# Prompt attention units: score, distance, slope and the row's extremum in one VectorE instruction for each quarter, with queries divided by their slope

## The chip, the core and the metric

One core of a Trainium2 chip runs the whole program once. The metric is the device time of one execution in microseconds (us), as the median of several. Engines work side by side and meet through semaphores: TensorE (PE) multiplies, VectorE (DVE) and ScalarE (ACT) read its PSUM banks, GpSimd (POOL) works in SBUF, and SyncE (SP) issues most of the DMAs. Everything here is float32.

## What is computed

Two decoder layers for 256 prompt tokens and 8 x 4 sample tokens. Layer 0 mixes tokens with a state-space model, layer 1 with sparse attention in three branches: compressed keys, selected blocks and a sliding window. Each of the 12 heads subtracts a distance penalty with its own slope:

```python
def alibi_slopes():
    h = jnp.arange(NSA_HEADS, dtype=F32) + 1.0
    return jnp.exp2(-8.0 * h / NSA_HEADS).reshape(NSA_KV_HEADS, NSA_GROUP)

def masked_softmax(s, mask):
    s = jnp.where(mask, s, NEG)
    p = jnp.exp(s - jnp.max(s, axis=-1, keepdims=True)) * mask
    return p / jnp.maximum(jnp.sum(p, axis=-1, keepdims=True), 1e-30)

# each branch, here the window
s = (jnp.einsum('bqhgd,bkhd->bqhgk', q, kv[..., 0, :]).astype(F32) * SCALE
     - slopes[None, :, :, None] * dist.astype(F32)[:, None, None, :])
p = masked_softmax(s, mask[:, None, None, :])
```

For the prompt, 256 tokens are fewer than the window and fewer than the selected blocks hold, so both branches are plain causal attention over all prompt keys.

## The kernel before

Activations lie feature by token: a tile is 128 features by 288 tokens (T: 256 prompt, 32 sample). Weights come in slabs through three buffers. The program is written out for each engine in its own order (`block.tensor`, `block.vector`, `block.scalar`, `block.gpsimd`, `block.sync`), and the engines meet at semaphores. The class `Banks` counts, for each PSUM bank, how often it was filled and given back: `take` waits for a filling, `give` returns the bank, `wait_given` waits until it was returned. `Chain` counts VectorE's own steps; `ch.step` is an instruction with a wait for it behind.

**Layer 1's input product** runs 18 tiles in the order of `IN_ORDER[1]`. VectorE scales each tile out of its bank (`in_evac`, L1665), by 0.125 for the query tiles (m < 6) and the memory queries. Between the tiles TensorE does other work (`beside_in`): compressed prompt keys, their scores (L893), gates (L913), the sample rows' gates (`row_gates`, L920), window scores of the samples (L937). On VectorE `prompt_cmp_scored` adds slope times distance to the compressed scores, 12 heads in 12 instructions over two token halves of 15 columns (L1858), takes the negative maxima (L1866), subtracts them (L1867); ScalarE takes the exponential (L1414), turns the samples' memory output (L1276) and then computes the gates (L1417, L1418).

**The unit loop** follows. A unit is a pair of heads of the prompt in one of two branches, 12 units in all, in SBUF buffers `SU[n % 3]`. Its scores have 384 columns a head: a quarter of 128 (the first 128 tokens see 128 keys) and one of 256 (the other 128 tokens see 256 keys), for each of two heads. In turn n:

- TensorE computes the scores of unit n + 1 (L1025), one share of page scores for the sample rows (`page_scores(n // 3, n % 3)`, L1068), turns the weights of unit n - 1 (L1036), multiplies those of unit n - 2 with the values (L1049 to L1056), and in turns 3 to 7 turns a part of the samples' window weights (L1079, L1081).
- VectorE adds the distances and takes the maxima (`unit_max(n)`, L1984 to L1989), normalises unit n - 1 (`unit_prob`, L2000 to L2008) and adds distances to the page scores (L1993). Turn 0 adds a maximum over the window rows (L2021), turn 2 their normalisation (L2031).
- ScalarE takes four exponentials with their sums (L1445) and copies what was turned (L1389).

The key pages of the samples lie in two buffers and come in four chunks of 3 shares of page scores. SyncE issues one half of the transfers and GpSimd the other (L412), chunk c + 2 once the last share of chunk c was computed (`banks.take(eng, ("sk", c - 2, H - 1))`). Each queue reads the page numbers of a chunk ahead of that wait (L388). Behind chunk 3 SyncE reads the page numbers of three samples' values (L395), issues the window values (L2188), then the value pages of samples 2, 4, 5 and 7 (L416), each behind a wait for its buffer (`wait_value_slot`); GpSimd does those of samples 0, 1, 3 and 6. After the loop VectorE finishes the selected blocks of the samples; their L2041 is already an instruction that adds, and takes a maximum along the row, in one (`tensor_tensor_reduce`, with its maximum read out behind it):

```python
ch.step(V.tensor_tensor_reduce(blk, blk, mask, 1.0, NEWMAX[:, h:h + 1], ALU.add, ALU.max, NS[:, h:h + 1]))
```

TensorE multiplies the window values and the value pages (L1115), and then come the output product (L509) and the feed-forward part (L731, L771). The constants of layer 1 come in one transfer (`cst2_in`, L2166), which SyncE issues ahead of the output slabs of layer 0's feed-forward part.

## Time and profile before

| | us |
|---|---|
| median of 3 runs | 1156.15 |
| lowest and highest | 1154.6, 1156.6 |
| profiled execution | 1155.58 |
| its span | 1153.9 |
| TensorE busy | 1079.0 (94%) |
| VectorE busy | 364.9 (32%) |
| ScalarE busy | 201.8 (17%) |
| GpSimd busy | 245.1 (21%) |

The span is what the profile shows from the first instruction to the last; 1.68 us of the execution lie around it. A busy share is an average over stages with different limits. The unit loop is the stretch from about 720 to 778 us, the value pages end at about 840, and the rest is the output product and the feed-forward part.

### The profile page before, as it was taken

What the parts mean: (1) busy time and instruction counts of PE and PEld (TensorE: products, weight loads), DVE (VectorE), ACT (ScalarE), POOL (GpSimd) and SP (SyncE); (2) the same over time, 40 slices, a digit from 0 to 9 for tenths busy, and PEclk for the clock granted to TensorE, in tenths of its full rate; (3) what the DMA queues carried; (4) which work ended last, traced back from release to release, by engine and by line L of the source; (5) the groups of instructions that cost most, each with busy time, mean ns of one, the idle gap of its engine ahead of it and who ended that gap; (6) DMA issues with size and microseconds to landing.
All of it is one profiled execution on the core that took longest, in us unless ns stands there. A gap on an engine that the chain in (4) does not pass through costs nothing.

```text
span 1153.9 us, 16960 instructions
## 1 busy us (share of the span) xinstructions
PE 1079.0 (94%) x6364; PEld 790.5 (69%) x6364; DVE 364.9 (32%) x783; ACT 201.8 (17%) x496; POOL 245.1 (21%) x314
## 2 busy tenths in 40 slices
PE   6999999999989999999999999785588999999996
PEld 5766666666767777777786776344466777777774
DVE  5629766630142111100023135895014211110002
ACT  3420001002231000010013132664013100000000
POOL 0608756730001101100000022257300110110000
PEclk9999999999989999999999999897698999999998
DMA  8827333431425656675343246368822444343431
GB/s 324 354 76 259 115 110 114 124 93 37 154 73 183 250 204 224 243 280 201 127 170 128 74 143 197 111 178 314 278 74 74 145 146 133 125 144 101 142 134 66
DMA packets 59118, 185.20 MB, mean 160 GB/s; under 512 B 8609, under 2 KB 39586, under 8 KB 48418
## 3 DMA queue, kind: packets, MB, share of 16 engines
q1 hardware_dynamic: 52322, 165.28, 41.3%
q0 software_dynamic: 6144, 12.59, 3.5%
q10 hardware_dynamic: 576, 6.29, 1.4%
q8 instruction: 50, 0.82, 0.3%
q14 instruction: 26, 0.21, 0.1%
HBM read 180.35 MB, written 10.02 MB: 165 GB/s over the span
## 4 chain that ended last, share of the span: by engine, by line
PE 87%; SPq 6%; issue 3%; DVE 2%; DMA 1%; ACT 0%; DVEq 0%
PE banks L731 30%; PE banks L509 16%; PE banks L771 15%; PE banks L707 15%; SPq L416 3%; PE banks L529 3%; SPq L412 2%; PE banks L677 1%; SPq L395 1%; PE banks L1115 1%; PE banks L690 1%; PE banks L575 1%; PE banks L863 1%; PE banks L484 1%; DMA slabs<-in_w 1%
## 5 line engine op out<-in xcount | busy, mean ns | idle before, releaser
L731 PE MATMUL banks<-normed,slabs 128*128 128x288 f32 x1408 | 347.1, 410 | 9.1 <-ACT normed L1224 9.1
L731 PEld LDWEIGHTS banks<-normed,slabs 128*128 128x128 f32 x1408 | 270.5, 192 | 85.5 <-issue 10.0
L771 PE MATMUL banks<-hidden,slabs 128*128 128x288 f32 x704 | 171.2, 406 | 1.5 <-issue 1.5
L707 PE MATMUL banks<-arena,phase 128*128 128x384 f32 x512 | 170.7, 490 | 0.0
L771 PEld LDWEIGHTS banks<-hidden,slabs 128*128 128x128 f32 x704 | 133.6, 190 | 39.1 <-issue 2.4
L707 PEld LDWEIGHTS banks<-arena,phase 128*128 128x128 f32 x512 | 95.5, 190 | 63.2 <-issue 0.2
L1520 POOL TENSOR_TENSOR projected<-projected,rstd 128x288 f32<-128x288 f32 x44 | 34.9, 793 | 440.8 <-ACT projected L1291 440.8
L509 PE MATMUL banks<-normed,slabs 128*128 128x288 f32 (+1 forms) x416 | 107.7, 411 | 1.2 <-ACT normed L1224 1.2
L509 PEld LDWEIGHTS banks<-normed,slabs 128*128 128x128 f32 (+1 forms) x416 | 75.5, 187 | 26.3 <-ACT normed L1224 3.2
L1606 DVE TENSOR_TENSOR normed<-normed 128x288 f32<-128x288 f32 x24 | 11.0, 459 | 199.0 <-ACT normed L1284 199.0
L1291 ACT ACTIVATE projected<-projected 128x288 f32<-128x288 f32 x44 | 19.5, 443 | 281.4 <-DVE projected L1653 281.4
L509 PE MATMUL banks<-mixed,slabs 128*128 128x288 f32 x256 | 64.2, 414 | 1.5 <-DVE mixed L2071 1.5
L1658 DVE TENSOR_TENSOR hidden<-projected,banks 128x288 f32<-128x288 f32 x44 | 20.0, 455 | 138.8 <-PE banks L731 130.0
L1653 DVE TENSOR_TENSOR projected<-banks,rstd 128x288 f32<-128x288 f32 x44 | 20.1, 457 | 127.8 <-PE banks L731 127.7
L509 PEld LDWEIGHTS banks<-mixed,slabs 128*128 128x128 f32 x256 | 49.6, 194 | 15.6 <-issue 1.6
L1284 ACT ACTIVATE normed<-banks 128x288 f32<-128x288 f32 x32 | 13.2, 411 | 251.3 <-PE banks L771 164.3
L412 POOL DMA_DIRECT2D arena<-in_slck x64 | 33.7, 527 | 101.3 <-PE banks L608 56.8
L529 PE MATMUL banks<-slabs,mixed 128*128 128x256 f32 x128 | 30.1, 397 | 8.8 <-DMA slabs<-in_w 8.8
L1614 DVE RECIPROCAL rstd<-rstd 128x288 f32<-128x288 f32 x8 | 15.6, 1954 | 63.0 <-ACT rstd L1215 63.0
L1561 POOL TENSOR_TENSOR phase_small<-normed,phase 128x512 f32<-128x512 f32 (+1 forms) x15 | 17.1, 1142 | 86.7 <-DVE normed L1799 57.6
L529 PEld LDWEIGHTS banks<-slabs,mixed 128*128 128x128 f32 x128 | 25.6, 201 | 12.7 <-issue 8.8
L1115 PE MATMUL banks<-arena,hidden 128*32 128x128 f32 (+1 forms) x256 | 15.4, 288 | 14.4 <-DMA phase<-in_slcv 8.9
(300 smaller groups left out, 1060.9 us busy)
## 6 DMA issues: line engine op xcount, KB each, us to landing
slabs<-in_wfi SPq DMA_DIRECT2D x44, 1024.0 KB, 4.9
slabs<-in_w SPq DMA_DIRECT2D x25, 1024.0 KB, 4.8
arena<-in_cmp SPq DMA_DIRECT2D x128, 192.0 KB, 2.8
slabs<-in_wfo SPq DMA_DIRECT2D x32, 704.0 KB, 4.0
arena<-in_slck POOLq DMA_DIRECT2D x64, 96.0 KB, 3.1
arena<-in_slck SPq DMA_DIRECT2D x64, 96.0 KB, 3.4
out_win_old<-in_winold SPq DMA_DIRECT2D x8, 762.0 KB, 6.4
arena<-in_slcv SPq DMA_DIRECT2D x48, 96.0 KB, 4.2
```

What stands on the lines that cost most here:

```text
L412: eng.dma_start(AR[lo:lo + 64, a:a + 384], page(slck_in, r)).then_inc(kpage_loaded[c % 2][parity], 16)
L416: eng.dma_start(VAL[b][:, 192 * n:192 * n + 192], page(slcv_in, r)).then_inc(vpage_loaded[b], 16)
L509: ins = nc.tensor.matmul(BK[b][0:n_out, 0:T], wt[:, k, c * P:c * P + n_out], rhs[:, k, :], start=(k == 0), stop=(k == kc - 1))
L529: ins = nc.tensor.matmul(BK[b][:, 0:256], MEMT[:, k, t * P:t * P + P], wt[:, k, :], start=(k == 0), stop=(k == KC - 1))
L707: ins = nc.tensor.matmul(out.rearrange("p h (g s) -> p h g s", s=8), W1S[:, c, a, j, :], PG[b % 2][:, :, c * 8 + j, :, :].rearrange("p g h ...
L731: return nc.tensor.matmul(BK[2 * (u % SLOTS) + c][:, 0:T], wt[:, k, c * P:c * P + P], Hn[:, k, :], start=(k == 0), stop=(k == KC - 1), ski ...
L771: ins = nc.tensor.matmul(BK[b][:, 0:T], wt[:, k, :], HD[:, 11 * kh + k, :], start=(kh + k == 0), stop=(kh * 11 + k == 21))
L1115: ins = nc.tensor.matmul(BK[6 + f][32 * q:32 * q + 32, c:c + n], probs[:, 48 * b + a:48 * b + a + 32], values(b)[:, c:c + n], start=first ...
L1291: A(z, z, ACT.Silu).then_inc(silu_done, 1)
L1520: tt(z, z, RST[:, :], ALU.mult).then_inc(up_done, 1)
L1653: banks.give(tt(z, BK[2 * (u % SLOTS)][:, 0:T], RST[:, :], ALU.mult), key)
L1658: banks.give(tt(HD[:, u, :], z, BK[2 * (u % SLOTS) + 1][:, 0:T], ALU.mult), up)
```

## The change

The query tiles are scaled by 0.125 divided by the slope of their head, for the prompt columns alone, from a new constant `qs` (one column for each of 6 tiles; a tile holds two heads); the 32 sample columns are scaled by 0.125 in an instruction of their own. The scores then are those of before divided by the slope, and (score + distance) x slope is the biased score. In `unit_max` each quarter of the scores is one `tensor_tensor_reduce`: the sum with the distances, times minus the slope, and the minimum along the row, written as the bias of the exponential; ScalarE takes the exponential with scale -1. The two separate sums and the two reductions go, and the semaphore `u_max` with them: ScalarE waits until both banks of the unit are given back, which the second quarters do. The two first quarters are followed by a wait for both. In `prompt_cmp_scored` the 12 sums become `tensor_tensor_reduce` too; their maxima are written to `CMX` and then overwritten by the reduction that stays.

```diff
--- before.py
+++ after.py
@@ -64,7 +64,7 @@
 C1 = {"ident": (0, 128), "ones": (128, 256), "tau": (256, 320), "halfpi": (320, 321), "eps": (321, 322)}
 C1N = 322
 _c2 = [("causal", 384), ("cmask_d", 30), ("cmask_m", 30), ("cmp_d", NCMP), ("win_d", WIN), ("new_d", 32),
-       ("slope", 3), ("gsel", 4), ("same", 128), ("spread", 128)]
+       ("slope", 3), ("qs", 6), ("gsel", 4), ("same", 128), ("spread", 128)]
 C2, _at = {}, 0
 for _n, _w in _c2:
     C2[_n] = (_at, _at + _w)
@@ -191,7 +191,7 @@
         AR = sb("arena", 12288)
         KV = sb("cmp_kv", NPG * H * 64)
         U = sb("phase", 8704)
-        XT = sb("phase_small", 2530)
+        XT = sb("phase_small", 2536)
         CS = sb("cst1", C1N)
         PRM = sb("params", PRN)
         SP5 = sb("s5_small", 13 * SC)
@@ -289,8 +289,8 @@
         QBD = U[:, 8288:8672].rearrange("p (b h r) -> p b h r", b=4, h=H)
         Q0 = W_[:, 2592:2976].rearrange("p (h r) -> p h r", h=H)
         VN = Hn_[:, 768:1152].rearrange("p (j e) -> p j e", e=64)
-        PC = XT[:, 2146:2530].rearrange("p (h n) -> p h n", h=H)
-        PCT = XT[:, 2146:2530]
+        PC = XT[:, 2152:2536].rearrange("p (h n) -> p h n", h=H)
+        PCT = XT[:, 2152:2536]
         PTN = Hn_[:, 1536:1920]
         PTNW = W_[:, 3072:3456]
         GT = HID[:, 6200:6236].rearrange("p (n g) -> p n g", g=G)
@@ -348,7 +348,7 @@
         win_used, cmp_used = sem("window_values_used"), sem("compressed_values_used")
         kv_stored, kd_done, pair_used = sem("kv_stored"), sem("prompt_keys_copied"), sem("pair_values_used")
         cp_scored, cp_exp, cp_prob = sem("prompt_cmp_scored"), sem("prompt_cmp_exp"), sem("prompt_cmp_prob")
-        u_max, u_exp, u_prob = sem("unit_max"), sem("unit_exp"), sem("unit_prob")
+        u_exp, u_prob = sem("unit_exp"), sem("unit_prob")
         u_weight = sem("unit_weights")
         qbd_done, q_done = sem("sample_query_blocks"), sem("sample_queries")
         sc_max, sc_exp, sc_prob = sem("sample_cmp_max"), sem("sample_cmp_exp"), sem("sample_cmp_prob")
@@ -1437,12 +1437,13 @@
 
             for n in range(14):
                 if n < 12:
-                    act.wait_ge(u_max, n + 1)
+                    for par in range(2):
+                        banks.wait_given(act, ("us", n, par))
                     for par in range(2):
                         for t in range(2):
                             s = SU[n % 3][:, par, P * t:P * t + P * (t + 1)]
                             j = 2 * t + par
-                            ins = A(s, s, ACT.Exp, bias=NM[n % 2][:, j:j + 1], accum_out=RS[n % 2][:, j:j + 1])
+                            ins = A(s, s, ACT.Exp, bias=NM[n % 2][:, j:j + 1], scale=-1.0, accum_out=RS[n % 2][:, j:j + 1])
                     ins.then_inc(u_exp, 1)
                 if n == 1:
                     row_exp(lambda h: SW[:, h, :], 3, sw_max, 1, sw_exp)
@@ -1661,8 +1662,13 @@
                 key = ("in", 1, m)
                 banks.take(dve, key)
                 src = BK[banks.uses[key][0]]
-                if m < 17:
-                    ins = stt(Z[:, m, :], src[:, 0:T], 0.125 if m < 6 or m >= 15 else 1.0, RST[:, :], ALU.mult, ALU.mult)
+                if m < 6:
+
+                    dve.wait_ge(cst2_loaded, 16)
+                    ch.step(stt(Z[:, m, 0:TP], src[:, 0:TP], c2("qs")[:, m:m + 1], RST[:, 0:TP], ALU.mult, ALU.mult))
+                    ins = stt(Z[:, m, TP:T], src[:, TP:T], 0.125, RST[:, TP:T], ALU.mult, ALU.mult)
+                elif m < 17:
+                    ins = stt(Z[:, m, :], src[:, 0:T], 0.125 if m >= 15 else 1.0, RST[:, :], ALU.mult, ALU.mult)
                 else:
                     ins = tt(GZ[0:36, :], src[0:36, 0:T], RST[0:36, :], ALU.mult)
                 banks.give(ins, key)
@@ -1855,7 +1861,9 @@
                     for h in range(H):
                         for gg in range(2):
                             hd = 4 * h + par + 2 * gg
-                            ins = stt(SCP[:, :, hd, :], cd, slopes[hd], v[:, :, h, gg, :], ALU.mult, ALU.add)
+                            n = 6 * par + 2 * h + gg
+                            ins = V.tensor_tensor_reduce(SCP[:, :, hd, :], v[:, :, h, gg, :], cd, slopes[hd], NEG, ALU.add, ALU.max,
+                                                         CMX[:, n:n + 1])
                             if h * 2 + gg < 5:
                                 ch.tick(ins)
                             else:
@@ -1979,14 +1987,21 @@
                 if n >= 3:
                     for par in range(2):
                         banks.take(dve, ("ut", n - 3, par))
-                for par in range(2):
-                    banks.take(dve, ("us", n, par))
-                    banks.give(stt(s[:, par, :], c2("causal"), slopes[4 * h + 2 * gg + par], BK[2 * (n % 2) + par][:, 0:3 * P],
-                                   ALU.mult, ALU.add), ("us", n, par))
-                for par in range(2):
-                    banks.wait_given(dve, ("us", n, par))
-                ch.step(V.tensor_reduce(NM[n % 2][:, 0:2], s[:, :, 0:P], AX_X, ALU.max, negate=True))
-                V.tensor_reduce(NM[n % 2][:, 2:4], s[:, :, P:3 * P], AX_X, ALU.max, negate=True).then_inc(u_max, 1)
+
+                for t in range(2):
+                    for par in range(2):
+                        if t == 0:
+                            banks.take(dve, ("us", n, par))
+                        a, b = P * t, P * t + P * (t + 1)
+                        ins = V.tensor_tensor_reduce(s[:, par, a:b], BK[2 * (n % 2) + par][:, a:b], c2("causal")[:, a:b],
+                                                     -slopes[4 * h + 2 * gg + par], -NEG, ALU.add, ALU.min,
+                                                     NM[n % 2][:, 2 * t + par:2 * t + par + 1])
+                        if t:
+                            banks.give(ins, ("us", n, par))
+                        else:
+                            ch.tick(ins)
+                    if t == 0:
+                        ch.sync()
 
             def page_scores_out(c, h):
                 banks.take(dve, ("sk", c, h))
@@ -2240,6 +2255,8 @@
     put("new_d", np.where((bt // 4 == q // 16) & (bt % 4 <= t), bt % 4 - t, NEG))
     slopes = np.exp2(-8.0 * (np.arange(12) + 1.0) / 12).reshape(H, G)
     put("slope", slopes[:, g[:, 0]].T)
+    flat = slopes.reshape(-1)
+    put("qs", 0.125 / np.where(q < 64, flat[None, 0::2], flat[None, 1::2]))
     put("gsel", g == np.arange(4)[None, :])
     put("same", (q // 16 == q.T // 16) & (q % 4 == q.T % 4))
     sp = np.zeros((P, P), f)
```

## Rows read from the trace of the kernel before

**Rows 1.** The page's part 4: the chain that ended last, by engine
```profile
PE 87%; SPq 6%; issue 3%; DVE 2%; DMA 1%; ACT 0%; DVEq 0%
```

**Rows 2.** Stages: length, busy PE, PEld, DVE, ACT, POOL, clock, DMA share, GB/s
```profile
750.00:775.00 25.00, 22.89 (x191) 11.25 (x189) 22.80 (x63) 17.43 (x61) 17.25 (x32) 1.00 0.61 184
...
800.00:825.00 25.00, 11.48 (x291) 10.20 (x291) 3.06 (x6) 3.16 (x5) 13.86 (x26) 0.66 0.96 311
```

**Rows 3.** Chain in order of time, 733 to 778 us: start, length, what
```profile
733.67 0.50 SPq L412
...
744.30 0.29 SPq L388
...
750.16 0.56 SPq L412
...
760.84 0.31 SPq L395
...
777.22 0.35 SPq L2188
```

**Rows 4.** TensorE's timeline: start, length, instructions, [idle before, who ended it]
```profile
728.81 1.54 PE L1036 MATMUL banks<-cst,hidden 128*128 128x128 f32 x6 [2.33 <-DVE hidden L2008]
...
731.87 1.59 PE L1068 MATMUL banks<-arena,phase 128*32 128x512 f32 x8
733.38 0.87 PE L1036 MATMUL banks<-cst,hidden 128*128 128x128 f32 x6
...
748.53 1.06 PE L1068 MATMUL banks<-arena,phase 128*32 128x512 f32 x8
...
773.94 1.06 PE L1068 MATMUL banks<-arena,phase 128*32 128x512 f32 x8
```

**Rows 5.** The same chain, 825 us to the end of the output product
```profile
825.28 1.85 DMA phase<-in_slcv
827.27 4.45 PE banks L1115 x99
...
842.12 32.96 PE banks L509 x128
```

**Rows 6.** VectorE's timeline, the maxima of unit 1 and what follows
```profile
725.17 1.01 DVE L1984 SCALAR_TENSOR_TENSOR hidden<-phase_small,banks 128x384 f32<-128x384 f32 x2
726.29 0.42 DVE L1988 TENSOR_REDUCE stats<-hidden 128x2 f32<-128x256 f32 x1
726.74 0.69 DVE L1989 TENSOR_REDUCE stats<-hidden 128x2 f32<-128x512 f32 x1
727.35 0.17 DVE L2000 RECIPROCAL cmp_hidden<-stats 128x4 f32<-128x4 f32 x1
```

**Rows 7.** VectorE's timeline, a fused sum and maximum (L2041)
```profile
777.79 2.35 DVE L2041 CUSTOM_DVE_ANT_1 phase<-phase,cmp_hidden 128x2048 f32<-128x2048 f32 x1
780.06 0.08 DVE L2041 DVE_READ_ACCUMULATOR2_ANT stats<- 128x1 f32 x1
780.18 0.15 DVE L2042 TENSOR_SCALAR stats<-stats 128x1 f32<-128x1 f32 x1
```

**Rows 8.** Timelines of VectorE, ScalarE, TensorE around the prompt's compressed scores
```profile
683.85 1.24 DVE L1858 SCALAR_TENSOR_TENSOR params<-phase_small,banks 128x30 f32<-128x30 f32 x12 [4.31 <-PE banks L893]
...
688.27 0.81 ACT L1276 ACTIVATE mixed<-banks 64x32 f32<-64x32 f32 x4 [1.42 <-PE banks L618]
...
690.51 0.17 ACT L1418 ACTIVATE cmp_hidden<-banks 32x36 f32<-32x36 f32 x1
...
693.31 0.41 PE L920 MATMUL banks<-cmp_hidden,phase_small 32*128 32x36 f32 x2
```

**Rows 9.** L1665: idle time of VectorE ahead of it (us, times)
```profile
  PE banks L509: 45.0, 14
```

**Rows 10.** TensorE's single microseconds: length, busy, clock, DMA share, GB/s
```profile
726.00:727.00 1.00, 0.48 (x4) 0.57 0.00 0
...
733.00:734.00 1.00, 1.00 (x10) 1.00 0.00 0
```

## The prediction

> **What bounds the kernel now.** I read the chain of work that ended last first: the tensor engine carries 87% of it, the queue that issues SyncE's DMAs 6%, the vector engine 2% [rows 1]. VectorE can only matter where it stands on that chain, so the next view is the busy time by stage. In the stretch with the 12 prompt units VectorE works 22.80 of 25 us, and that is where the change acts; in the one with the selected blocks' values it works 3.06, and the DMA engines are 96% busy [rows 2]. A saturated VectorE invites the sum "12 units times the saving". The chain in order of time says otherwise. From 733.67 us on SyncE's queue has no free moment [rows 3]: it issues the 16 key transfers of chunk 2 (733.67), reads the 16 page numbers of chunk 3 (744.30 on), issues its transfers (750.16), reads 48 page numbers for the values (760.84 on) and issues the window values at 777.22. That order is the queue's own pace. What each step waits for is a product that TensorE finished before: the last scores of chunk 1 (unit 5) run from 748.53 for 1.06 us, to 749.59; a release takes some 0.2 us (for unit 2 the product ends at 731.87 + 1.59 = 733.46 and the queue moves at 733.67), so the queue could have moved at 749.80 and moved at 750.16: slack 0.36 us [rows 3, 4]. The last page scores are there by 773.94 + 1.06 = 775.0 [rows 4], well before 777.77, when the first value transfer goes. Then the same queue goes on with the values, and the last of them starts at 825.28 to land; TensorE begins with them at 827.27, the output product follows at 842.12, and from there TensorE is the chain to the end, with nothing of the change in it [rows 5, 1].
>
> So the loop hangs on the end by one thread: how early **unit 2's** page scores are done (733.46), as that starts SyncE's queue. Before them stand, on VectorE, the maxima of units 0 and 1 and the weights of unit 0; TensorE turns unit 0 at 728.81, after 2.33 us of waiting for VectorE's L2008, then issues the scores of unit 3 and the page scores in order [rows 4].
>
> **The unit's maxima.** Now: two sums of 384 columns out of PSUM (L1984), a wait, a reduction of 256 (L1988), one of 512 (L1989). Unit 1: from 725.17 to the next instruction at 727.35, 2.18 us [rows 6]. Then: four fused instructions, two of 128 and two of 256 columns, each with its accumulator read, and one wait between the pairs. The trace has one fused instruction of this kind, L2041 on 2048 columns: 2.35 us, its read 2.27 us after its start (780.06 - 777.79), 0.08 long, the next instruction, behind a wait, at +2.39 [rows 7]. At VectorE's pace in these rows (L1989 against L1988: 256 more columns in 0.27 us, 1.04 ns a column) 2048 columns are 2.13 us, so a fused instruction with its read costs 0.14 + 0.08 = 0.22 us beyond its columns, 0.26 with a wait. The unit then costs 768 columns = 0.80, 4 x 0.22 = 0.88, a wait 0.04: **1.72 us, a saving of 0.46**. Bounds: if nothing overlaps, each has its whole duration, 0.22 beyond its columns, its read of 0.08 and a gap of 0.04 (4 x 0.34 + 0.80 = 2.16), and the saving is 0.02; if a fused instruction costs no more than L1984's second one adds (the pair takes 1.01 us for durations of 0.55, so 0.46 for 384 columns, 0.06 beyond them [rows 6]) it is 2.18 - 0.80 - 0.24 - 0.04 = 1.10. I take 0.46, as L2041 is the same instruction; only its PSUM input isn't shown, and L1984's PSUM input costs nothing that can be seen in 0.46.
> A rule that speaks against the change is weighed here. The pair of L1984 overlaps by 0.09 us [rows 6]. The Trainium skill ("VectorE: DVE Perf Modes", The DRAIN you can't avoid) says that an instruction cannot issue before the one ahead has emptied the pipe, and its rules for kernel authors say not to fuse for speed but to keep the number of operations small. Here the number rises, from 4 to 8 with the reads. By that rule the saving would be about that of the lower bound, 0.02, and the end would not move; this trace speaks for overlap.
>
> What of it reaches the end: two maxima stand before unit 2's page scores, so 2 x 0.46 = **0.92 us** earlier. Three stand before those of unit 5 (units 3 to 5 carry window transposes, and TensorE runs there in its own order), which moves them 1.4 us: still in time, so SyncE keeps its own pace. The other ten maxima save 4.6 us of VectorE that end as idle time: every later consumer of the loop (value pages, window values) waits for the queue. GpSimd's queue follows unit 5 and moves by more than SyncE's. ScalarE's start of a unit moves with the maxima, and its wait for two banks instead of one semaphore has VectorE's last instruction behind it as before; the bank is given back 0.5 us later within a unit, for scores due a whole unit later.
>
> **The evacuations** of query tiles (L1665, m < 6): six of 0.46 us become 256 columns and 32 columns with a wait between. By the 30-column rows (0.18 us alone, 0.10 in a row: 12 in 1.24 [rows 8]) that is 0.1 to 0.25 us more each. VectorE waits 45.0 us for TensorE over 14 of the 17 tiles of that line [rows 9]: nothing on the path. The new wait for the constants stands for a transfer that SyncE issues (L2166) ahead of layer 0's 16 feed-forward output slabs, all of which TensorE has used up by then. Dividing the queries by their slope is in that same instruction, and the constants grow by 6 columns of a transfer: nothing.
>
> **The prompt's compressed scores** (L1858): 12 sums of 30 columns, 1.24 us together, become 12 fused ones at 0.03 + 0.22 = 0.25: 3.0 us, and the reduction behind them (L1866) stays. That is 1.8 us more (-0.1 to 3.2, by the bounds of 0.06 and 0.34 beyond the columns of each). Who waits: ScalarE's exponential (L1414), then the gates, which end at 690.51 + 0.17 = 690.68, and TensorE takes the row gates at 693.31: 2.6 us; in between ScalarE waits 1.42 us for TensorE (L1276), which absorbs as much. Cover 4.0 us, cost nothing; if the cover is gone, what exceeds it goes one for one to the end of the input product [rows 8].
>
> **Sum.** Profiled execution: 1155.58 us, span 1153.9, 1.68 around it; 1155.58 - 0.92 = 1154.66. The median shown is 1156.15, 0.57 above the profiled one; the forecast in its terms is 1156.15 - 0.92 = **1155.2 us**.
>
> **Rivals.** (1) The clock follows. It falls to 0.57 of full in 726 to 727 us and is back at 1.00 in 733 to 734 [rows 10], so at the 1.2 GHz level while TensorE does unit 0's transposes to unit 2's page scores (6 transposes in 1.54, against 0.87 at full clock [rows 4]). Before it fell TensorE had been idle for most of 722.4 to 728.8; both gaps shrink, by 0.46 each. If it no longer falls, that stretch (4.65 us) gives back up to 1.8 us more, and the unit 5 product becomes the limit: it moves 1.4 + 0.6 (VectorE's wait at 733.5 goes too) on top of its slack 0.36, 2.4 us in all: 1153.8. Against it: most of that idle time stays. (2) All 12 units count: the queue would have to wait for the loop, 12 x 0.46 = 5.5, so 1150.6. Against it: SyncE's rows without a gap. (3) Slower: the fixed cost of a fused instruction out of PSUM is what decides; from 0.34 us ((2.18 - 0.80 - 0.04) / 4) on, a unit loses. At 0.5 a unit takes 2.84, 0.66 more: 1.3 us at unit 2, and the last page scores come 7.9 us later, 782.9, where the queue wants them at 777.77 + 1.3: 3.8 more; the 12 small ones then take 6.4 instead of 1.24, 5.1 against a cover of 4.0: 1.1 more. Sum 6.2: 1162.4. Against it: 0.22 in L2041. (4) The change doesn't do what it says: four fused instructions with reads cost as much as the four now (lower bound), 1156.2.
>
> **Chances.** Forecast 0.68; clock 0.10; all units 0.07; slower 0.06; no saving 0.09. Measurement tells about 0.2%, 2.3 us: the clock case lies on that line and is split, the second is clearly faster, and 0.03 goes to unforeseen shifts of the clock (first output product at 842, window values at 788) on the fast side, 0.02 on the slow side. Faster 0.16, within 0.2% 0.76, slower 0.08. The range takes in the bounds 0.02 and 1.10 (1156.1 to 1154.0), the clock case at 1153.8 and a spread of a microsecond as the three times show (1154.6 to 1156.6): 1152.8 to 1157.1.
>
> **What would show it.** Right: 8 instructions in about 1.7 us per unit; TensorE's first transposes near 727.9; SyncE's chunk 2 at about 732.7 and the window values at about 776.3; GpSimd's chunk 3 earlier by more than that; idle time of VectorE in the loop up by 4 us or more. Wrong: SyncE's queue with a gap before chunk 3 (then the loop does bound it), a fused instruction with more than 0.3 us of fixed cost, TensorE waiting at L920, or the clock at 1.00 through 726 to 733.

## Result and profile after

| | before | after |
|---|---|---|
| median of 22 (us) | 1155.56 | 1152.99 |
| lowest and highest | 1152.72, 1159.07 | 1149.6, 1155.87 |
| profiled execution | 1155.58 | 1154.98 |
| its span | 1153.9 | 1153.3 |

The ratio is 0.9976 (95%: 0.9968 to 0.9985): 0.24% or 2.8 us faster (1.7 to 3.7) by the ratio, 2.6 by the medians. That is just over the 0.2% that a measurement tells. The absolute time lies inside the predicted range, but the change was forecast at 0.92 us, so its size was missed by about three times.

The profiled executions differ by 0.6 us only. The loop starts 1.9 us later in that of after (722.20 against 720.30), with the row gates (L920) later by the same 1.90. That isn't the change: in two more profiles of before the loop starts at 721.85 and 721.97, in two of after at 721.77 and 721.56. So times inside the loop are given below from the first maximum of unit 0.

The page of after, part 1 (busy time of each engine) and part 4, the chain by engine:

```profile
PE 1076.6 (93%) x6364; PEld 792.0 (69%) x6364; DVE 356.2 (31%) x849; ACT 201.1 (17%) x496; POOL 244.1 (21%) x314
...
PE 85%; SPq 7%; issue 3%; DVE 3%; DMA 1%; ACT 1%; DVEq 0%
```

The two stages by windows (columns as in [rows 2]):

```profile
750.00:775.00 25.00, 21.95 (x185) 11.11 (x178) 18.62 (x84) 16.91 (x61) 16.36 (x31) 1.00 0.64 191
800.00:825.00 25.00, 12.00 (x291) 10.72 (x291) 2.82 (x5) 3.16 (x5) 12.50 (x24) 0.72 0.96 307
```

VectorE works 4.2 us less in the 25 us of the loop (22.80 before, [rows 2]) and the chain keeps its make-up: TensorE, then SyncE's queue (87% and 6% before, [rows 1]). VectorE's timeline of after, unit 1 (answers to [rows 6]):

```profile
726.14 0.28 DVE L1996 CUSTOM_DVE_ANT_0 hidden<-banks,phase_small 128x128 f32<-128x128 f32 x1
726.35 0.09 DVE L1996 DVE_READ_ACCUMULATOR2_ANT stats<- 128x1 f32 x1
726.35 0.29 DVE L1996 CUSTOM_DVE_ANT_0 hidden<-banks,phase_small 128x128 f32<-128x128 f32 x1
726.56 0.08 DVE L1996 DVE_READ_ACCUMULATOR2_ANT stats<- 128x1 f32 x1
726.68 0.42 DVE L1996 CUSTOM_DVE_ANT_0 hidden<-banks,phase_small 128x256 f32<-128x256 f32 x1
727.03 0.08 DVE L1996 DVE_READ_ACCUMULATOR2_ANT stats<- 128x1 f32 x1
727.03 0.42 DVE L1996 CUSTOM_DVE_ANT_0 hidden<-banks,phase_small 128x256 f32<-128x256 f32 x1
727.37 0.08 DVE L1996 DVE_READ_ACCUMULATOR2_ANT stats<- 128x1 f32 x1
727.37 0.17 DVE L2015 RECIPROCAL cmp_hidden<-stats 128x4 f32<-128x4 f32 x1
```

Eight instructions from 726.14 to 727.37: 1.23 us, against 2.18. Look at equal start times: the accumulator read and the instruction behind it start together (726.35, 727.03, 727.37). A fused instruction of 128 columns costs 0.21 from start to start, one of 256 costs 0.35 or 0.34; at 1.04 ns a column that leaves 0.08 beyond the columns. The wait between the pairs shows as 0.12 (726.56 to 726.68).

The prompt's compressed scores, VectorE of after, first and last of 12 fused and what follows, then TensorE's row gates (answers to [rows 8]):

```profile
685.80 0.19 DVE L1865 CUSTOM_DVE_ANT_0 params<-banks,phase_small 128x30 f32<-128x30 f32 x1 [4.36 <-PE banks L893]
...
687.12 0.19 DVE L1865 CUSTOM_DVE_ANT_0 params<-banks,phase_small 128x30 f32<-128x30 f32 x1
687.23 0.08 DVE L1865 DVE_READ_ACCUMULATOR2_ANT cmp_hidden<- 128x1 f32 x1
687.45 0.53 DVE L1874 TENSOR_REDUCE cmp_hidden<-params 128x24 f32<-128x360 f32 x1
```
```profile
695.21 0.41 PE L920 MATMUL banks<-cmp_hidden,phase_small 32*128 32x36 f32 x2
```

Start to start is 0.12 us here ((687.12 - 685.80) / 11), and the step to the reduction takes 1.65 against 1.37 before: 0.28 more. The chain of after in order of time, the loop (answers to [rows 3]):

```profile
728.84 1.54 PE banks L1036 x6
730.38 1.58 PE banks L1025 x8
731.97 1.21 PE banks L1068 x8
733.34 0.50 SPq L412
...
750.54 0.56 SPq L412
...
778.15 0.35 SPq L2203
```

SyncE's queue again follows unit 2's page scores by 0.2 us (733.34), and again goes from chunk to chunk without waiting for a score. Its pace isn't quite fixed, though: single transfers of 0.49 us took 1.18 and 1.04 in this profile (at 743.43 and 760.68) and 1.58 in the second profile of after. TensorE's timeline of after (answers to [rows 4]):

```profile
731.89 1.23 PE L1068 MATMUL banks<-arena,phase 128*32 128x512 f32 x8
...
764.58 1.06 PE L1068 MATMUL banks<-arena,phase 128*32 128x512 f32 x8 [2.44 <-DMA arena<-in_slck]
```

The last row is new: in unit 9 TensorE waits 2.44 us for the key pages of chunk 3 (1.52 and 2.07 in two more profiles of after, never in three of before). At that place the loop has become faster than the queues that feed it. TensorE's clock by single microseconds (answers to [rows 10]) and the chain's end (answers to [rows 5]), both of after:

```profile
727.00:728.00 1.00, 0.34 (x4) 1.00 0.00 0
728.00:729.00 1.00, 0.16 (x1) 0.93 0.03 8
729.00:730.00 1.00, 1.00 (x6) 0.50 0.00 0
...
733.00:734.00 1.00, 1.00 (x12) 1.00 0.00 0
```
```profile
825.24 3.22 DMA phase<-in_slcv
828.59 3.65 PE banks L1115 x99
835.21 5.33 PE banks L1115 x100
843.44 31.28 PE banks L509 x128
```

The clock still falls to the 1.2 GHz level some 6 us into the loop, behind idle time of TensorE, as before. In the profile of after shown here it is back sooner: unit 2's page scores take 1.23 us here, 1.59 in that of before and 1.93 in the four repeats of the table below. Three profiles of each kernel, with the loop's first maximum as zero (us, in the order of this document's profile, then the repeats):

| event | before | after | means |
|---|---|---|---|
| SyncE issues chunk 2 | 13.37, 13.71, 13.71 | 11.14, 11.84, 11.84 | -2.0 |
| SyncE issues chunk 3 | 29.86, 30.2, 30.2 | 28.34, 28.33, 28.33 | -1.8 |
| window values issued | 56.92, 57.24, 57.25 | 55.95, 56.47, 55.38 | -1.2 |
| SyncE's last value page issued | 105.31, 105.47, 105.33 | 103.37, 103.87, 103.19 | -1.9 |
| output product starts | 121.82, 121.84, 121.32 | 121.24, 120.48, 119.55 | -1.2 |
| its length | 32.96, 31.28, 31.28 | 31.28, 31.27, 31.28 | -0.6 |
| end of the span | 433.6, 431.45, 431.23 | 431.1, 430.23, 428.24 | -2.2 |

The repeats are the cleaner comparison for chunk 2, as their clocks are alike there: 13.71 against 11.84 in both pairs, 1.87 us. Not all of what the queue gains arrives: the last value page is 1.9 us earlier, the output product only 1.2. Another 1.0 us of the 2.2 at the end lies behind that, 0.6 of it in one slow output product of before.

### The profile page after: what moved, and what is told of

Its sections match the earlier page's. It is cut to its first block, busy times and chain, and to the rows that moved or that the text cites. A ratio compares the mean times of both kernels' runs of the same rounds, so it can differ in the third digit from the quotient of the medians.

```text
span 1153.3 us, 17032 instructions
## 1 busy us (share of the span) xinstructions
PE 1076.6 (93%) x6364; PEld 792.0 (69%) x6364; DVE 356.2 (31%) x849; ACT 201.1 (17%) x496; POOL 244.1 (21%) x314
## 4 chain that ended last, share of the span: by engine, by line
PE 85%; SPq 7%; issue 3%; DVE 3%; DMA 1%; ACT 1%; DVEq 0%
PE banks L731 30%; PE banks L509 15%; PE banks L771 15%; PE banks L707 13%; SPq L416 3%; PE banks L529 3%; SPq L412 2%; SPq L395 1%; PE banks L677 1%; PE banks L1115 1%; PE banks L690 1%; PE banks L575 1%; SPq L2154 1%; PE banks L863 1%; DMA slabs<-in_w 1%
## 5 line engine op out<-in xcount | busy, mean ns | idle before, releaser
L509 PEld LDWEIGHTS banks<-mixed,slabs 128*128 128x128 f32 x256 | 48.6, 190 | 14.9 <-issue 1.6
```

The lines of the kernel that those rows point to most:

```text
L509: ins = nc.tensor.matmul(BK[b][0:n_out, 0:T], wt[:, k, c * P:c * P + n_out], rhs[:, k, :], start=(k == 0), stop=(k == kc - 1))
```

## Experiments

**After and before again,** unchanged, each with an interval of its own against before.

> The changed kernel again, beside the three others on the same chip. Theory A (two units ahead of unit 2's page scores start SyncE's queue earlier, and a unit saves 2.18 - 1.23 = 0.95 us instead of 0.46): 1.9 to 2.3 us faster than before. In its profile the time from the loop's first unit instruction to SyncE's first transfer of chunk 2 is 11.1 us (13.4 before), and to the window values about 54.8 (56.9 before). Theory B (the gain comes from TensorE's clock, at whatever place it happens to be faster): the same total, but these two distances need not move by the same amount.

> The kernel before once more, for a second profile. In the first, TensorE's clock was at 0.50 when the output product of layer 1 began, and it took 32.96 us; in four profiles with a fast start of the loop (the changed kernel twice, two fused units, dummies) 31.28, in that with ten fused units 32.74. Theory A2 (the place of the product in the clock's ups and downs follows from how early SyncE's values land, so the gain is 1.5 to 1.9 us of chain plus 1.5 of clock): 32.7 to 33 again, loop start to SyncE's chunk 2 13.4, window values 56.9. Chance: 31.28 at least now and then, and the rest as in the first.

Measured: after 0.9973 (0.9964 to 0.9983), before 1.0001 (0.9986 to 1.0017). The gain comes back. Chunk 2 went 11.84 us after the loop's start (11.1 expected), the window values at 56.47 (54.8 expected). A single execution more of each (after 1151.46, before 1154.94 us) gave the third profiles of the table:

> The changed kernel, one more profile. So far the last value transfer was issued 103.4 and 103.9 us after the loop's start, against 105.3 and 105.5 before, and the output product took 31.28 us in both. If the last landing carries the gain: 103.4 to 104.0 again. If the output product's clock is chance: 32.7 to 33.0 can occur here too.

> The kernel before, a third profile: last value transfer issued 105.2 to 105.6 us after the loop's start. The output product took 32.96 and 31.28 so far: if the slow start of it belongs to this kernel it is the slow one at least as often as not; if it is chance, either.

The idea that a slow first stretch of the output product (32.96) belongs to before isn't borne out: it is there in one of three profiles of before, in none of three of after, and again in four of the kernels below, three of them with fused units (32.74, 32.85 and 33.04). At these counts that can be chance.

**Units 0 and 1 alone, and the ten others alone.** The change for some pairs of units (0 and 1, or 2 to 11), the form of before for the rest:

```diff
+FUSED = [0]                      # the other kernel: [1, 2, 3, 4, 5]
+if n // 2 not in FUSED:
+    for par in range(2):
+        banks.take(dve, ("us", n, par))
+        banks.give(stt(s[:, par, :], c2("causal"), slopes[...], BK[...][:, 0:3 * P], ALU.mult, ALU.add), ("us", n, par))
+    ...
+    ch.step(V.tensor_reduce(NM[n % 2][:, 0:2], s[:, :, 0:P], AX_X, ALU.max, negate=True))
+    V.tensor_reduce(NM[n % 2][:, 2:4], s[:, :, P:3 * P], AX_X, ALU.max, negate=True).then_inc(u_max, 1)
+    return
```

> Only units 0 and 1 take the fused form; units 2 to 11 and 10 of the 12 compressed-score instructions are as before. Theory A: the whole gain, 1.9 to 2.3 us faster than before, level with the changed kernel within 0.5 us; loop start to SyncE's chunk 2 11.1 us. Rival, all units count: a sixth of the gain, 0.4 us. Theory B (clock): chunk 2 as in the changed kernel, as the gaps of TensorE are the same up to unit 2; a second fall of the clock at unit 2's transposes comes back, as there only two savings stand before it, and the total is about a microsecond smaller.

> Only units 2 to 11 take the fused form; units 0 and 1 as before. Theory A: no gain, within 0.5 us of before, although VectorE is about 9.5 us less busy in the loop; loop start to SyncE's chunk 2 13.4 us as before; VectorE and TensorE wait longer in turns 4 to 9. Rival, all units count: five sixths of the gain, 2.1 us faster.

Measured: units 0 and 1 alone 0.9978 (0.9966 to 0.9989), the ten others 1.0002 (0.9992 to 1.0012). Two units give the whole gain. The ten give none that can be measured (at most 0.9 us by the interval), although VectorE ends the loop earlier with them (53.98 us after its start, 57.49 before). Their SyncE events are those of before (chunk 2 at 13.71, last value page at 105.51). The ten-unit kernel also carries the split evacuations of 6 tiles and 10 of 12 fused compressed scores, so it shows that the part ahead of the loop costs nothing measurable: at most 1.4 us by the interval, if the ten units give nothing.

**TensorE's clock in turns 0 and 1 of before.** Ten extra products into a free bank keep TensorE busy where it waited; nothing is left out. They also make TensorE's program longer by ten products, which matters below.

```diff
                 if n < 12:
                     page_scores(n // H, n % H)
+                for _ in range({0: 6, 1: 4}.get(n, 0)):
+                    nc.tensor.matmul(BK[6][:, 0:T], ones, X[:, 0, :], start=True, stop=True)
```

> The kernel before, with dummy products of 288 columns on TensorE in the two gaps where it waits: 6 behind unit 0's page scores, 4 behind those of turn 1, into a bank that nobody reads. They leave nothing out. Clock theory: the granted clock stays at 1.00 from 722 to 733 us of before's timeline, the stretch from unit 0's transposes to unit 2's page scores takes 2.8 to 3.0 us instead of 4.65, SyncE's chunk 2 starts up to 1.8 us earlier, and the whole is 1.0 to 1.8 us faster (1.0 if unit 5's scores then hold the queue). If the clock has no part in it: no change; if the dummies run into the work behind them: up to 0.5 slower.

Measured: 0.9971 (0.9959 to 0.9982), 3.3 us by the medians. TensorE's single microseconds of that kernel (length, busy, clock, DMA share, GB/s):

```profile
728.00:729.00 1.00, 1.00 (x5) 1.00 0.00 0
729.00:730.00 1.00, 1.00 (x5) 1.00 0.00 0
730.00:731.00 1.00, 0.78 (x7) 1.00 0.00 0
```

The engine stays at the 2.4 GHz level, and SyncE's chunk 2 goes at 11.45, 2.1 us earlier than before. Chunk 3 however goes at 29.64, 0.3 us behind GpSimd's (29.31), which moves when unit 5's scores end: VectorE still has its old pace there, and those scores now hold the queue. The last value page is even issued 0.7 us later than before (106.09). So the time didn't come along the path that I followed. It came behind the values: from the second pair's values to the output product it is 12.0 us, against 13.8 to 14.9 in the three profiles of before, and the product takes 31.28. Two chains in order of time show where, before and then with the ten products ("issue" is time in which TensorE waits for nothing that the profile shows):

```profile
827.27 4.45 PE banks L1115 x99
831.72 2.17 issue
833.89 2.84 PE banks L1115 x64
836.73 1.17 issue
837.89 1.32 PE banks L1115 x32
```
```profile
829.69 6.39 PE banks L1117 x207
836.08 0.99 issue
837.07 1.70 PE banks L1117 x65
```

Both do the same 272 matmul records. TensorE stands still for 3.3 us among them before (3.1 and 2.2 in the other two profiles, 2.9 in the mean) and for 1.0 with the ten products, so some 1.9 of the 2.4 us are this idle time; the clock is at the 1.2 GHz level for 4.0 to 5.3 us of the stretch in all four. The pause has a fixed place in TensorE's program: behind the 99th record, and often once more behind the 227th, in each of the 13 profiles without extra products. With extra products there is one pause of over 0.2 us: behind the 211th record with 8 of them, the 207th with 10 and the 199th with 14, two records earlier than the 227th for each added product. So this part of the gain goes with where the added instructions shift the pause, not with the clock. The trace's DMA records of the queue that the page calls "instruction" (q8) fit: in before its transfers start at 815.1, 831.6 and 835.5 us, the second where the pause begins; with the ten products at 814.1, 819.0 and 834.9, so one of them already falls into TensorE's wait for the values. No run varies this alone.

**TensorE's clock behind the values.** Fourteen such products after the first pair of values, on before:

```diff
                 banks.filled(ins, f"so{f}")
+                if f == 0:
+                    for _ in range(14):
+                        nc.tensor.matmul(BK[5][:, 0:T], ones, X[:, 0, :], start=True, stop=True)
```

> The kernel before, with 14 dummy products of 288 columns on TensorE behind the first four samples' value products, where it waits 9 us for the last values, into a bank that nobody reads. They leave nothing out. If the clock is what costs there: the second four samples' products take about 2 us less and the output product 31.28 instead of 32.96, 3 to 4 us faster in all, with the transfers where they were. If only the time of the last landing counts: no change. Theory A has nothing against either; it prices only what stands ahead of the landing.

Measured: 0.999 (0.9979 to 1.0002): not told from no change. Its chain at the end:

```profile
829.80 2.22 DMA phase<-in_slcv
832.15 4.38 PE banks L1115 x199
838.80 1.86 PE banks L1115 x60
843.57 32.97 PE banks L509 x128
```

From the second pair's values to the output product it is 11.4 us, about 3 less than before, but SyncE's last value page came 3 us later (108.33), and the product began in the slow clock again (32.97). TensorE runs these value products wholly at the 2.4 GHz level (granted clock 1.00 from 823.5 to 844.0 us), with a pause of 2.3 us among them, so here it is the clock that shortens the stretch. Two changes that cancel, in one profile; why the pages came later is open.

**SyncE's page numbers ahead, on before.** The thread says that the queue's own work, not VectorE, spaces the loop's end. So the numbers of two samples' values are read where SyncE waits anyway, ahead of chunk 2, and the third's behind the window values:

```diff
             sp.dma_start(kv_out, Z_[:, 6 * T:15 * T]).then_inc(kv_stored, 16)
+            numbers = {b: value_numbers(SP, b) for b in (2, 4)}
             load_key_pages(sp, SP, 2, 0)
             load_key_pages(sp, SP, 3, 0)
-            numbers = {b: value_numbers(SP, b) for b in (2, 4, 5)}
             banks.take(sp, ("sk", 2, H - 1))
             sp.dma_start(AR[:, 0:6144], winv_in).then_inc(winv_loaded, 16)
+            numbers[5] = value_numbers(SP, 5)
```

> The kernel before, with SyncE reading the page numbers of two samples' values (32 of 48) before its transfers of chunk 2, in its idle time from 717 to 733 us, and the third's after the window values. Theory A (SyncE's own pace from chunk 2 on sets the end): the window values start at about 763 instead of 777.2, samples' values from 775, the last of SyncE's values about 6 us earlier; GpSimd's last values (819 + 3.5) then set the end: 4 us faster, 1152. Rival (TensorE's clock and the loop itself set it): within 1 us of before.

Measured: 0.996 (0.9945 to 0.9975), -4.6 us by the ratio (-2.9 to -6.4). SyncE's timeline of that kernel:

```profile
735.21 27.17 SPq L412 DMA_DIRECT2D arena<-in_slck  x32
764.39 0.35 SPq L2188 DMA_DIRECT2D arena<-in_winv  x1
776.74 24.19 SPq L416 DMA_DIRECT2D arena<-in_slcv  x32
```

The window values go 2 us behind chunk 3 instead of 16, at 42.68 instead of 57.1, the last value page 5.8 us earlier (99.53), and the end follows, with every instruction of VectorE as before. Moving register reads on a queue brought 4.6 us where the change brought 2.8; the intervals overlap a little.

**The same on both queues, on after and on before.** GpSimd too reads the numbers of its first two samples ahead of its chunk 2:

```diff
             for c in range(4):
+                if c == 2:
+                    early = {b: value_numbers(POOL, b) for b in (0, 1)}
                 load_key_pages(pool, POOL, c, 1)
```

> The changed kernel, with the page numbers read ahead on both queues (two samples' on SyncE as in the run above, two on GpSimd in its idle time ahead of chunk 2). Theory A: with both queues off the path the loop's own end counts, and with it all 12 savings; values of sample 0 start 5 us earlier, those of 1 and 2 at 51 us after the loop's start, the last lands some 7 us earlier than in the changed kernel (5 to 9, as the DMA engines are 96% busy there): 1146. Rival (the DMA engines hold it already): 0 to 2 us faster than the changed kernel.

> The kernel before with the page numbers read ahead on both queues, to stand beside the changed kernel with the same (0.994 of before). In that one's profile unit 9's scores wait 4.9 us for the key pages of chunk 3, so the loop is again held by the queues. Theory A: the queues' start at unit 2's scores still counts, so this is 1.9 us behind it: 0.9955 to 0.996 of before. Rival (with the queues relieved all 12 savings count): 6 us or more behind it, level with before.

Measured: on after 0.994 (0.9927 to 0.9953), on before 0.9929 (0.9913 to 0.9946), each against before. I had expected 1146 us for after (measured 1149.61) and before some 1.9 us behind it; the two can't be told apart, and what the change gave is no longer seen. The chain of after with both, in order of time, and TensorE's wait in unit 9 there:

```profile
718.18 0.36 SPq L2201
718.58 0.31 SPq L395
...
733.90 0.30 SPq L388
735.40 0.50 SPq L412
```
```profile
768.08 1.93 PE L1068 MATMUL banks<-arena,phase 128*32 128x512 f32 x8 [4.94 <-DMA arena<-in_slck]
```

SyncE stores keys and values at 718.18 and then reads numbers until 735.2: it is still reading when unit 2's scores are there, so chunk 2 goes at 12.91 (13.23 on before). The same reads that saved time behind chunk 3 now stand on the thread ahead of chunk 2, and later TensorE waits 4.94 us for key pages. That is not all: by these two profiles the last value page is even issued 1.1 us later on after (98.69 against 97.55 by its start), which no run explains.

**Those reads earlier still.** Two kernels move them ahead of the wait for the input product's tiles and the store, on before and on after; a third adds the products in turns 0 and 1 (5 and 3 of them). A fourth had those products without the earlier reads.

```diff
             load_key_pages(sp, SP, 1, 0)
+            numbers = {b: value_numbers(SP, b) for b in (2, 4)}
             for m in range(6, 15):
                 banks.wait_given(sp, ("in", 1, m))
```

> The changed kernel, page numbers ahead on both queues, and 5 and 3 dummy products in TensorE's gaps of turns 0 and 1. Theory A: unit 2's scores come some 2 us earlier, the queues start earlier, and unit 5's scores then hold the next chunk, so 1 to 2 us faster than without the dummies: 0.992 to 0.993 of before. Rival (the dummies' gain in the kernel before was only the later clock's luck): level with the version without them, 0.994.

> The kernel before with the page numbers read ahead on both queues as above, but SyncE's two samples ahead of the kv store, so that the queue is ready some 11 us before unit 2's scores are done. Theory A: chunk 2 starts 13.7 us after the loop's start, by unit 2's scores; level with the version above within 0.7 us: 0.993.

> The same with the changed kernel. In the version above SyncE was still reading numbers until 12.9 us after the loop's start, so the change could bring its queue only 0.3 us. Theory A (unit 2's scores start the queue and two savings stand ahead of them): chunk 2 now starts at 11.8, 1.9 us earlier than in the kernel before with the same, and the whole is 1 to 2 us faster than that: 0.9915. Rival (with the numbers ahead something else holds the end): level with it.

> The same, with 5 and 3 dummy products in TensorE's gaps of turns 0 and 1. Theory A: chunk 2 starts at about 10 us; unit 5's scores hold chunk 3; a further 0.5 to 1.5 us: 0.990 to 0.991. Rival: level with the one without dummies.

| kernel | chunk 2 at | last value page at | ratio to before (95%) |
|---|---|---|---|
| on before, early reads | 13.42 | 97.61 | 0.9935 (0.9916 to 0.9953) |
| on after, early reads | 11.84 | 95.99 | 0.9927 (0.9908 to 0.9945) |
| on after, early reads and products | 10.05 | 93.48 | 0.9892 (0.9873 to 0.9911) |
| on after, products, reads not so early | 12.91 | 100.45 | 0.9913 (0.9892 to 0.9934) |

With the reads out of the way the change is visible in the profile again: chunk 2 and the last value page 1.6 us earlier each. The end isn't: in these profiles it comes 0.4 us later on after, as the output product takes 32.85 us there and 31.28 on before. The medians (1148.19 and 1147.0) differ by 1.2 us, which the intervals don't resolve, so the rival of this run (something else holds the end) isn't out. With the products too, the kernel takes 1143.87 us against 1155.89 of before on the same chip: 1.1% faster, the best version found, although its output product began in the slow clock too (33.04 us). How much of the gain is chunk 2 and how much the shorter pause among the value products (1.7 us here, 2.7 without the products) isn't separated. In the fourth the products shorten nothing at chunk 2 (12.91 as without them), as SyncE was the late one; its gain over the kernel without them, 0.9913 against 0.9940, is not resolved, as the intervals just overlap; there too the pause is shorter (0.6 us against 2.2).

## Why the prediction was right and wrong

**The bound and the place: right.** The loop hangs on the end by unit 2's page scores and SyncE's queue. Units 0 and 1 alone give 0.9978, the ten others 1.0002, and the queue's own work, moved, gives 0.996. The rival of all 12 units (1150.6) falls by the same run. What the thread doesn't carry is its last part: from the last value page to the output product 0.7 us of the gain is lost in the means, and the pause of TensorE in that stretch (2.0 to 3.3 us without extra products) was in no term of the sum.

**The size of a unit's saving: wrong, and this is the step that failed.** I wrote that a fused instruction with its read costs 0.22 us beyond its columns and that a unit saves 0.46. It costs 0.08, and a unit saves 2.18 - 1.23 = 0.95, inside the bounds of 0.02 to 1.10 and near the upper one. The working shows where it goes: 4 x (0.22 - 0.08) = 0.56 less for the instructions, the one wait 0.12 instead of 0.04, so 0.48 less than the 1.72. L2041, my source, is a step: the instruction behind it waits for the read. In the unit nothing waits for one, and the read of 0.08 lies beside the next instruction. My pace was a little off as well: 0.27 us for 256 columns is 1.05 ns, not 1.04, and by 1.05 L2041's cost beyond its columns comes out at 0.19, still far from 0.08. I had the bound from L1984's overlapping pair, 0.06 beyond the columns, in hand and chose the row with the same opcode over the row with the same situation.

The rule that I weighed, of the Trainium skill ("VectorE: DVE Perf Modes", The DRAIN you can't avoid), that an instruction can't issue before the one ahead has left the pipe, would have given 0.02. This trace shows otherwise for this sequence: the 256 columns at 726.68 last 0.42, and two instructions start at 0.35. The same section of the Trainium skill also says that a next operation that is not held starts earlier, which I left out; the trace agrees that it can. The advice of the Trainium skill to keep the number of operations small (Rules for kernel authors of the same page) would have kept the slower form here: eight instructions take 1.23, the four of before 2.18, as they go over 768 columns instead of 1536.

**Twice the saving: right up to the queue.** 2 x 0.95 = 1.9, and SyncE's chunk 2 moved by 2.0, its last value page by 1.9 in the means of three profiles. The output product moved by 1.2, the end by 2.2 in them and by 2.6 in the medians (2.8 by the ratio). That 1.9 and 2.2 lie so close is in part luck: 0.7 is lost ahead of the output product and 1.0 won behind its start, of which 0.6 is the slow product in one profile of before (1.7 in that one). The 0.3 to 0.9 us beyond 1.9 lie within the interval (1.7 to 3.7) and aren't explained. The absolute time (1152.99) lies inside the range by 0.2 us only; that it does owes to the range's width and not to the 0.92.

**SyncE's slack of 0.36 for unit 5: right.** GpSimd's chunk 3, which follows unit 5 directly, moved by 3.2 us (30.03 to 26.79; 3.0 in the means of three profiles, where three units save 2.85), and SyncE, at its own pace, went 0.9 to 1.6 us behind it. The clock experiment is the counter-proof: with unit 2 early and unit 5 not, the queue did wait.

**Ahead of the loop: right in the result, too high in the term.** The compressed scores cost 0.28 us more, not 1.8, for the same reason of the overlapped reads; hidden either way, as no cover was used up. The ten-unit kernel bounds the lot at 1.4 us. Evacuations: 256 and 32 columns take 0.48 and 0.19 us, and TensorE waits for them 0.4 us once, as before.

**The clock rival: its condition did not come, its price was about right.** The clock fell in all three profiles of after. Where it was held up by other means, chunk 2 went 2.1 us earlier (I had said up to 1.8 for that stretch) and unit 5 became the limit, as the rival said. What it didn't foresee is that the kernel would gain 3.3 us all the same, behind the values, and there mostly by a shorter pause of TensorE (1.0 us against 2.9). That the change's own gain comes from the clock is out: in the repeats, where the clock is low for 6.8 us in both kernels and unit 2's page scores take 1.93 us in both, chunk 2 still moves by 1.87.

**Slower and no saving: out.** The fixed cost would have had to be over 0.34.

**The chances.** 0.76 stood on "within 0.2%", 0.16 on faster; the result, 0.24%, is just on the fast side. With 0.95 for a unit the forecast would have been 1.9 us, still within 0.2%: the place of the line, 2.3 us, lies inside the interval of the result.

## What to carry to other kernels

Price a new instruction by the row in the same situation (does anything wait for it?) ahead of the row with the same opcode, and read a cost from start to start, not from durations. When an engine is busy 91% of a stage, that alone doesn't say that saving nearly a fifth of its work moves the end; look for the queue that spaces the stage: here ten of twelve savings vanished, and moving register reads on SyncE's queue brought 4.6 us. What is moved ahead on such a queue costs again as soon as it is still running when the event comes that the thread waits for, so move it to where the queue has long been idle: that brought chunk 2 from 12.91 to 11.84 here, though no gain in the whole time that the intervals resolve. And extra instructions that are to test one thing (the clock) also shift where an engine pauses in its program: compare the whole chain, stretch by stretch, before a gain is put down to what they were meant for.

## What the runs showed of the hardware

- An instruction with an accumulator output out of PSUM costs 0.08 to 0.09 us beyond its columns in a row of them (30, 128 and 256 columns: 0.12, 0.21 and 0.35 us from start to start). Its accumulator read takes 0.08 us and lies beside the next instruction.
- Reading page numbers into registers is work of the queue: 16 key transfers take 0.67 us each, and 48 page numbers for the values stand between chunk 3 and the window values, 16 us by the profile of before (760.84 to 777.22). "Perfetto Trace Analysis" of the Trainium skill (What "DMA-bound" means) names the issuing sequencer as a bound of its own, seen as a track solid with DMA slices. The trace agrees that the sequencer can be the bound, with the difference that about half of SyncE's track from 733 to 777 us of before is reads, not DMA slices (5.9 us for chunk 3, 16.4 for the values).
- TensorE's clock at 842 us, far behind the change, decides 1.7 us: the output product takes 32.96 us when it starts at the 1.2 GHz level and 31.28 when it doesn't, in executions of the same kernel.
- TensorE pauses for 2.0 to 3.3 us in all among the last 272 matmul records of the values, waiting for nothing that the profile shows, at the same records in 13 profiles of nine kernels. Eight to fourteen extra products ahead of them move the pause to an earlier record, and those in turns 0 and 1 leave it at 0.6 to 1.7 us. That it is the loading of instructions is argued from the transfers of queue q8, not shown by a run of its own.
